# Reordering the weight blocks of a fused decoder layer on eight cores

## The chip, the cores and the metric

The kernel runs on all 8 cores of one Trainium2 chip. Each core computes 32 of the 256 rows of the output, and reads nearly all weights itself. The metric is the device time in microseconds of the slowest core. Three timed runs of the kernel before gave 665.49, 665.65 and 668.76 us, a median of 665.65 us.

## The reference

One decoder layer in fp32: a combined input projection feeds a spatial gating unit and a differential attention, an output projection joins them, then comes cross attention over a memory of 256 rows, and then a product-key expert mixer. Cut to what matters here:

```python
z = rmsnorm(h) @ w_in                       # 2048 x 5120
u, v = gelu(z[:2048]) -> (8 heads x 128 each)
out_sgu  = u * (w_s @ rmsnorm(v) + b_s)     # spatial gating
out_diff = rmsnorm(diff_attention(q, k, d, lam, rel_bias))
h = h + concat(out_sgu, out_diff) @ w_out   # 2048 x 2048
k, v = rmsnorm(mem) @ w_ckv                 # 2048 x 4096, 4 heads of 512
q = rmsnorm(rmsnorm(h) @ w_cq)              # 2048 x 2048
h = h + softmax(q k^T) v @ w_co
h = h + peer(rmsnorm(h), peer_wq, keys, U, V)   # top-16 experts of 8 heads
```

## The kernel before

Every projection is cut into blocks of 512 output columns, and a block into 8 units of 256 input rows (two chunks of 128). A unit is 512 KB of weights, and one DMA brings two units, 1 MB. The blocks have letters: `k`, `q`, `u`, `v` and `d` of `w_in` (keys, queries, the two halves of the gating unit, values of the differential attention), `c` (keys of the cross attention, from `w_ckv`), `o` of `w_out`, `x` of `w_cq` (queries of the cross attention), `y` (values, from `w_ckv`), `w` of `w_co`, `p` of `peer_wq`. There are 2 blocks each of k, q, u, v and d and 4 each of c, o, x, y, w and p.

The order is written out by hand in `SEGMENTS` (L59). Each name there stands for the next four units of its block, half a block; the text calls it a half. One list of steps results, and every engine walks through the same list (`each_unit`, L281).

- SyncE issues the weights in this order into a ring of 22 units, 11 transfers (`RAW`, L42). Transfer i waits until TensorE has used the units of transfer i-11 (L344 and the semaphore `used`), and until transfer i-4 has landed (`UNDER_WAY`, L48), so four are under way at most.
- TensorE multiplies unit after unit (`stream`). Blocks that all 256 rows need (k, c) and v (128 rows) are split into high and low parts: ScalarE makes `w_hi`, VectorE makes `w_lo`, and a unit is 12 matmuls (k, c) or 6 (v) of 512 columns. The other blocks multiply only the core's own 32 rows. Of these a unit of u, q, o, x, y, w or p is 2 matmuls of 512 columns, each shown as 2 rows in the profile, and a unit of d is 8 matmuls of 128 columns.
- What has to happen with a finished block (norms, transposes, scores, softmax) is `side(name, r)`: the part r of it is done r+1 units after the block's end, on each engine at the same step of the list. So the place of a block in the list also sets when its side work comes.

TensorE, VectorE and ScalarE take their instructions in order, so a wait in a side part also holds back the units behind it. GpSimd loads the memory rows (`natural`, 2 MB) when TensorE has read the rows of x for the last time. From step `MEM_FROM` (L294) on, these are transposed and may be split, ahead of block c0, the first that needs them.

After the last weight block a core gathers rows of the two expert tables; with the weights it reads 216.24 MB in all.

Of the kernel before, what the change touches and what calls it, by code (L numbers as in the profile page):

```python
# [14 lines left out]
ALU = mybir.AluOpType  # L15
# [40 lines left out]

SEGMENTS = ("k0 k0", "k1 q0 q1 k1 q0 q1", "v0 u0 v0 u0 v1 u1 v1 u1", "d0 d1 c0 d0 c0 d1",  # L59
            "o0 c1 o1 o0 c1 o1", "o2 c2 o3 o2 c2 o3", "c3 x0 x0 c3 x1 x1",  # L60
            *(f"{b} {b}" for b in ("x2", "x3", "y0", "y1", "y2", "y3", "w0", "w1", "w2", "w3", "p0", "p1", "pause", "p2", "p3")))
STEPS, _next = [], {}
for _b in " ".join(SEGMENTS).split():
    for _ in range(4):
# [4 lines left out]
AT = {unit: g for g, unit in enumerate(SCHEDULE)}  # L69
# [71 lines left out]
def hybrid_layer(nc, x_rows, x_first, w_first, x_own, mem, small, onehot, rel_bias, w_in, w_ckv, w_out, w_cq, w_co, peer_wq,  # L141
                 keys, peer_u, peer_v, out):
    sources = {"w_in": w_in, "w_ckv": w_ckv, "w_out": w_out, "w_cq": w_cq, "w_co": w_co, "peer_wq": peer_wq}
    ctx = ExitStack()
    with ctx:
# [18 lines left out]
        k_m = second[:, 0:2048].rearrange("p (b m c) -> p b m c", b=2, m=2)  # L164
# [26 lines left out]
        h, hg, stat = (sb(n, [P, KC, OWN]) for n in ("h", "hg", "stat"))  # L191
        sqo = sb("sqo", [P, KC, OWN])
        eights = sb("eights", [P, 4, 8, OWN])
        qT, qsq, mixed, uT = (eights[:, n] for n in range(4))
# [63 lines left out]
        u_scaled, u_gelu, gated = sem("u_scaled"), sem("u_gelu"), sem("gated")  # L258
# [32 lines left out]

        LAST_HN = max(AT[b, UNITS - 1] for b in ORDER if b[0] in "kv")

        MEM_FROM = AT["d0", 3]  # L294
        HN_UNITS = BY_STEP[LAST_HN]

        def split_ahead(name, r):
# [334 lines left out]
        def _(dve):  # L632
# [32 lines left out]
                    inverse(rsx[:]).then_inc(x_norm, 1)  # L665

            junk = logit[:].rearrange("p (b a) m -> p b (a m)", b=2)

            def spread(a, n):

# [98 lines left out]
            def side(name, r):  # L769
                kind, b = name[0], int(name[1])  # L770
# [4 lines left out]
                if name == "k1" and r in (3, 4):  # L775
                    m = r - 3
# [31 lines left out]
                if name == "v1" and r == 8:  # L808
                    dve.wait_ge(gating_ps, 1)
                    st.run(TT(mixed, ps[7][:, 0:8 * OWN].rearrange("p (h t) -> p h t", t=OWN), spread(smalls[:, SGG:SGG + SGU_H], OWN), ALU.mult))  # L810
                    st.run(TT(mixed, mixed, smalls[:, SGB:SGB + SGU_H * OWN].rearrange("p (h t) -> p h t", t=OWN), ALU.add))
                if name == "q1" and r in (10, 11):
                    a = r - 10
                    if a == 0:
                        dve.wait_ge(bias_in, 8 * 16)
                    dve.wait_ge(score_ps, 1)
                    st.run(TT(logit[:, 2 * a:2 * a + 2], ps[6 + a][:].rearrange("p (h k) -> p h k", h=2),
                              bias[:, 2 * a:2 * a + 2].rearrange("p h s k -> p h (s k)"), ALU.add))
                    if a == 1:
                        dve.tensor_reduce(mx, logit[:], AX.X, ALU.max, negate=True).then_inc(logit_max, 1)  # L820
# [19 lines left out]
                if name == "q1" and r == 14:  # L840
# [1 line left out]
                    st.run(dve.reciprocal(sm, sm))  # L842
                    st.run(TS(sm, sm, coef_c, None, ALU.mult))
                    TT(logit[:], logit[:], spread(sm, TOK), ALU.mult).then_inc(weights, 1)
                if name == "u1":
                    if r == 5:
                        dve.wait_ge(u_gelu, 1)
                        TT(stat[:, 0:8], uT, mixed, ALU.mult).then_inc(gated, 1)
                if name == "d1":
                    if r == 4:  # L850
                        dve.wait_ge(o_root, 1)
# [4 lines left out]
                if kind == "c":  # L856
                    if r == 0:
                        dve.wait_ge(evac, NUM[name] + 1)
                        for m in range(2):
                            dve.tensor_tensor_reduce(junk[:, m], k_m[:, b % 2, m], k_m[:, b % 2, m], 1.0, 0.0, ALU.mult, ALU.add,  # L860
                                                     css[:, 2 * b + m:2 * b + m + 1]).then_inc(c_sums, 1)
                    if r == 2:
                        dve.wait_ge(c_root, b + 1)
                        s_ = css[:, 2 * b:2 * b + 2]
                        st.run(inverse(s_))
                        for m in range(2):
                            k_ = k_m[:, b % 2, m]
                            TS(k_, k_, s_[:, m:m + 1], None, ALU.mult).then_inc(c_ready, 1)
                    if r == 6:
                        dve.wait_ge(c_turned, 2 * b + 2)  # L870
                        dve.tensor_copy(kT_m[:, 4 * b + 2:4 * b + 4].rearrange("p a m -> p (a m)"), ps[6][:]).then_inc(c_out_d, 1)
# [81 lines left out]
        def _(pe):  # L953
# [75 lines left out]
            def turn(name):  # L1029
# [11 lines left out]
                    ins = pe.matmul(ps[4][:, c * OWN:(c + 1) * OWN], y[:, a % 2, c * P:(c + 1) * P], four[:], start=True, stop=True)  # L1041
                ins.then_inc(turned, 1)

            def side(name, r):
                kind, b = name[0], int(name[1])
                if name in TURN and r == 2:
# [54 lines left out]
                    pe.matmul(ps[7][:, 0:8 * OWN], ones_v[:], qsq.rearrange("p h t -> p (h t)"), start=True, stop=True).then_inc(o_mean, 1)  # L1101
                if kind == "c" and r == 5:
                    pe.wait_ge(c_ready, 2 * b + 2)
                    if b:
                        pe.wait_ge(c_out_a, b)
                        pe.wait_ge(c_out_d, b)
                    if b == 3:
                        pe.wait_ge(x_exp, 1)
                    for a in range(2):
                        for c in range(2):  # L1110
                            for m in range(2):
                                at = c * TOK + m * P
                                ins = pe.transpose(ps[5 + a][:, at:at + P], k_m[:, b % 2, m, (2 * a + c) * P:(2 * a + c + 1) * P], ident[:])
                        ins.then_inc(c_turned, 1)
# [12 lines left out]
                if kind == "x":  # L1127
                    if r == 7:
                        pe.wait_ge(xq_ready, b + 1)
                        pe.wait_ge(c_out_a, 4 if b else 3)  # L1130
                        pe.wait_ge(c_out_d, 4 if b else 3)
                        if b:
                            pe.wait_ge(x_exp, b)
                        for c in range(4):
                            ins = pe.matmul(ps[6][0:OWN, 0:TOK], cq[:, c], kT_m[:, 4 * b + c], start=(c == 0), stop=(c == 3))
                        ins.then_inc(x_score, 1)
                    if r == 10:
                        pe.wait_ge(x_prob, b + 1)
                        for m in range(2):
                            ins = pe.matmul(ps[7][:, m * OWN:(m + 1) * OWN], cp[:, m * P:(m + 1) * P], ident[0:OWN, 0:OWN], start=True, stop=True)  # L1140
                        ins.then_inc(x_pT, 1)
                    if b % 2 and r in (12, 14):
                        n = (r - 12) // 2
                        if n == 0:
                            pe.wait_ge(x_pT_out, b + 1)
                            pe.wait_ge(c_out_a, 4)
                        if n == 1:
                            pe.wait_ge(x_ctx_g, b)
                        for k in range(8 * n, 8 * n + 8):
                            at = k % 8 * 2 * OWN  # L1150
                            for m in range(2):
                                ins = pe.matmul(ps[5][:, at:at + 2 * OWN], rows_of[:, k, m], pT[:, m], start=(m == 0), stop=(m == 1))  # L1152
                        ins.then_inc(x_ctx, 1)
# [112 lines left out]
```

## Time and profile before

| | us |
|---|---|
| median of three timed runs | 665.65 |
| the profiled execution, as timed | 669.12 |
| its span on the slowest core (core 6) | 667.3 |
| spans of the eight cores | 660.2 to 667.3 |
| TensorE busy | 471.8 (71%) |
| VectorE busy | 261.3 (39%) |
| ScalarE busy | 164.4 (25%) |
| GpSimd busy | 130.9 (20%) |
| read from HBM per core | 216.24 MB |

The profiled execution lies 3.5 us above the median of the timed runs, and 1.8 us of it lie outside the span. Read the engines' shares together with where they lie: TensorE is busy nine tenths of nearly every slice up to 350 us and three to five tenths afterwards.

### The profile page before, as it was taken

What the parts mean: (1) busy time and instruction counts of PE and PEld (TensorE: products, weight loads), DVE (VectorE), ACT (ScalarE), POOL (GpSimd) and SP (SyncE); (2) the same over time, 40 slices, a digit from 0 to 9 for tenths busy, and PEclk for the clock granted to TensorE, in tenths of its full rate; (3) what the DMA queues carried; (4) which work ended last, traced back from release to release, by engine and by line L of the source; (5) the groups of instructions that cost most, each with busy time, mean ns of one, the idle gap of its engine ahead of it and who ended that gap; (6) DMA issues with size and microseconds to landing.
All of it is one profiled execution on the core that took longest, in us unless ns stands there. A gap on an engine that the chain in (4) does not pass through costs nothing.

```text
span 667.3 us, 6829 instructions; the slowest of 8 cores (660.2 to 667.3 us)
## 1 busy us (share of the span) xinstructions
PE 471.8 (71%) x2670; PEld 265.1 (40%) x2670; DVE 261.3 (39%) x434; ACT 164.4 (25%) x272; POOL 130.9 (20%) x120
## 2 busy tenths in 40 slices
PE   5998798999999999999996658861453233232333
PEld 4875366778666667646562213230230000000000
DVE  2633585346544236232210000152576433534343
ACT  4526356256633234132400001030020000000000
POOL 2202200010000101000000000003643454545441
PEclk9998798999999699999997686785565555555555
DMA  8999999999999999999999999999999999999995
GB/s 241 336 341 318 323 330 343 336 332 331 332 339 340 338 328 334 335 337 333 338 332 336 337 327 339 335 328 313 292 323 332 331 321 331 325 330 333 330 336 188
DMA packets 31056, 216.96 MB, mean 325 GB/s; under 512 B 3741, under 2 KB 3749, under 8 KB 5168
## 3 DMA queue, kind: packets, MB, share of 16 engines
q1 hardware_dynamic: 21168, 146.74, 65.7%
q0 software_dynamic: 9856, 69.79, 32.0%
q8 instruction: 21, 0.34, 0.2%
q14 instruction: 11, 0.09, 0.0%
HBM read 216.24 MB, written 0.27 MB: 324 GB/s over the span
## 4 chain that ended last, share of the span: by engine, by line
DMA 56%; PE 31%; DVE 8%; issue 3%; ACT 2%; POOL 0%; POOLq 0%; SPq 0%; ACTq 0%; DVEq 0%
DMA raw<-in_w_in 9%; DMA raw<-in_w_co 8%; DMA place<-in_peer_u,index 8%; PE ps L1015 7%; DMA raw<-in_peer_u,index 7%; PE ps L999 5%; PE ps L1000 4%; PE ps L1001 4%; DMA raw<-in_w_out 4%; DMA raw<-in_peer_wq 4%; DMA second<-in_peer_v,index 4%; DMA raw<-in_w_ckv 4%; DMA second<-in_peer_u,index 4%; PE ps L1152 2%; PE ps L1041 2%
## 5 line engine op out<-in xcount | busy, mean ns | idle before, releaser
L643 DVE TENSOR_TENSOR w_lo<-raw,w_hi 128x1024 fp32r<-128x1024 f32 x64 | 78.5, 1235 | 69.0 <-ACT w_hi L459 67.9
L999 PE MATMUL ps<-w_hi,hn_hi 128*128 128x512 f32 x224 | 95.4, 426 | 3.3 <-DVE w_lo L643 3.0
L1000 PE MATMUL ps<-w_lo,hn_hi 128*128 128x512 f32 x224 | 90.5, 404 | 0.0
L1001 PE MATMUL ps<-w_hi,hn_lo 128*128 128x512 f32 x224 | 90.3, 403 | 0.0
L459 ACT ACTIVATE w_hi<-raw 128x1024 fp32r<-128x1024 f32 x64 | 66.9, 1056 | 65.8 <-PE ps L1001 37.8
L1015 PE MATMUL ps<-raw,hg 128*32 128x512 f32 x384 | 68.6, 679 | 10.9 <-DMA raw<-in_peer_wq 10.2
L1015 PE MATMUL ps<-raw,stat 128*32 128x512 f32 x256 | 50.3, 767 | 17.0 <-DMA raw<-in_w_co 17.0
L423 POOL TENSOR_TENSOR sqo<-h 128x128 f32<-128x128 f32 x8 | 3.6, 456 | 265.0 <-DVE h L713 265.0
L999 PEld LDWEIGHTS ps<-w_hi,hn_hi 128*128 128x128 f32 x224 | 43.9, 196 | 25.4 <-issue 9.3
L618 ACT ACTIVATE act_u<-act_u 128x1 f32<-128x1 f32 x32 | 6.5, 203 | 191.4 <-DVE act_u L767 191.4
L1041 PE MATMUL ps<-four,y 128*128 128x32 f32 x192 | 32.7, 322 | 27.8 <-ACT y L502 27.8
L1041 PEld LDWEIGHTS ps<-four,y 128*128 128x128 f32 x192 | 30.9, 242 | 46.8 <-issue 46.4
L1188 PE MATMUL ps<-place,picked 128*32 128x512 f32 x80 | 18.5, 1012 | 43.7 <-DMA place<-in_peer_v,index 39.3
L1001 PEld LDWEIGHTS ps<-w_hi,hn_lo 128*128 128x128 f32 x224 | 43.9, 196 | 10.1
L1188 PE MATMUL ps<-second,picked 128*32 128x512 f32 x80 | 18.9, 1010 | 40.8 <-DMA second<-in_peer_v,index 36.2
L1000 PEld LDWEIGHTS ps<-w_lo,hn_hi 128*128 128x128 f32 x224 | 44.0, 197 | 8.1
L767 DVE CUSTOM_DVE_ANT_0 place<-place,natural 128x2048 f32<-128x2048 f32 x14 | 32.1, 2291 | 37.2 <-DMA place<-in_peer_u,index 37.2
L502 ACT ACTIVATE y<-ps 128x512 f32<-128x512 f32 (+1 forms) x26 | 14.7, 567 | 106.7 <-PE ps L1015 106.7
L443 POOL DMA_INDIRECT place<-in_peer_u,index x14 | 27.3, 1953 | 52.4 <-DVE index L753 29.4
L767 DVE CUSTOM_DVE_ANT_0 raw<-raw,natural 128x2048 f32<-128x2048 f32 x10 | 22.9, 2293 | 32.7 <-DMA raw<-in_peer_u,index 32.7
L1015 PEld LDWEIGHTS ps<-raw,hg 128*32 128x32 f32 x384 | 13.4, 117 | 38.5 <-issue 25.8
L1188 PE MATMUL ps<-raw,picked 128*32 128x512 f32 x56 | 13.1, 991 | 21.6 <-DMA raw<-in_peer_v,index 17.8
(216 smaller groups left out, 537.2 us busy)
## 6 DMA issues: line engine op xcount, KB each, us to landing
raw<-in_w_in SPq DMA_DIRECT2D x39, 1024.0 KB, 12.8
raw<-in_w_ckv SPq DMA_DIRECT2D x32, 1024.0 KB, 12.6
raw<-in_w_out SPq DMA_DIRECT2D x16, 1024.0 KB, 12.6
raw<-in_w_cq SPq DMA_DIRECT2D x16, 1024.0 KB, 12.7
raw<-in_w_co SPq DMA_DIRECT2D x16, 1024.0 KB, 12.6
raw<-in_peer_wq SPq DMA_DIRECT2D x16, 1024.0 KB, 12.6
natural<-in_mem POOLq DMA_DIRECT2D x2, 1024.0 KB, 11.5
natural<-in_x_rows SPq DMA_DIRECT2D x3, 512.0 KB, 13.1
```

The lines of the kernel that those rows point to most:

```text
L443: pool.indirect_dma_start(out=slots[i % SLOTS], out_offset=None, in_=peer_u if kind == "u" else peer_v, in_offset=bass.IndirectOffsetOnAxi ...
L459: act.activation(w_hi[:, n % NH], raw[:, PLACE[b, r] % RAW], ACT.Copy).then_inc(hi_done, 1)
L502: act.activation(y[:, TURN[name] % 2, 0:cols], ps[bank][:, 0:cols], ACT.Copy).then_inc(evac, 1)
L643: TT(w_lo[:, at], raw[:, at], w_hi[:, NTH_UNIT[b, r] % NH].bitcast(F32), ALU.subtract).then_inc(lo_done, 1)
L767: dve.tensor_tensor_reduce(row, row, x4, 1.0, 0.0, ALU.mult, ALU.add, act_u[:, n:n + 1]).then_inc(dotted, 1)
L999: pe.matmul(o, sh, wh, start=(k == 0), stop=False)
L1000: pe.matmul(o, sh, wl, start=False, stop=False)
L1001: ins = pe.matmul(o, sl, wh, start=False, stop=(k == KC - 1))
L1015: ins = pe.matmul(ps[bank][q], s, raw[:, i % RAW, kk * NB:(kk + 1) * NB], start=(k < 4), stop=(k >= KC - 4))
L1041: ins = pe.matmul(ps[4][:, c * OWN:(c + 1) * OWN], y[:, a % 2, c * P:(c + 1) * P], four[:], start=True, stop=True)
L1152: ins = pe.matmul(ps[5][:, at:at + 2 * OWN], rows_of[:, k, m], pT[:, m], start=(m == 0), stop=(m == 1))
L1188: ins = pe.matmul(ps[0][OWN * s:OWN * (s + 1)], picked[:, n % 4], slots[i % SLOTS][:, s * NB:(s + 1) * NB], start=False, stop=(n == PICKS ...
```

## The change

Blocks move in the list. The two halves of v1 stood among those of u1, and now stand among the d blocks. The first half of v0 now comes after the first of u0. The keys of the cross attention, c0 to c3, stood from between the d blocks to before x1, and now run from between o1 and o0 to just before the last half of x3. Every block has the same units, bytes and matmuls as before. With the blocks their side work moves. Five edits go along with it:

- `MEM_FROM` becomes step 3 of o0 in place of step 3 of d0.
- The product of the gated half (`stat[:, 0:8]`) moves from the side work of u1 to the end of that of v1, which is now the later of the two.
- The squares of c's keys are written to `eights` in place of `logit`, as scratch space.
- The waits for free PSUM banks 5 and 6 before c's transposes, x's scores and x's context are now made by one helper, which waits for all earlier users of these banks in the program's order.
- A count of what has been asked for stands in the place of the constants in these waits.

```diff
-SEGMENTS = ("k0 k0", "k1 q0 q1 k1 q0 q1", "v0 u0 v0 u0 v1 u1 v1 u1", "d0 d1 c0 d0 c0 d1",
-            "o0 c1 o1 o0 c1 o1", "o2 c2 o3 o2 c2 o3", "c3 x0 x0 c3 x1 x1",
+SEGMENTS = ("k0 k0", "k1 q0 q1 k1 q0 q1", "u0 v0 u0 v0 u1 u1", "v1 d0 v1 d1 d0 d1",
+            "o0 o1 c0 o0 c0 o1", "o2 c1 o3 o2 c1 o3", "c2 x0 x0 c2 x1 x1", "x2 c3 x2 x3 c3 x3",
...
-        MEM_FROM = AT["d0", 3]
+        MEM_FROM = AT["o0", 3]
...
+            c_junk = eights[:].rearrange("p (b a) h t -> p b (a h t)", b=2)
...
+                    dve.wait_ge(u_gelu, 1)
+                    TT(stat[:, 0:8], uT, mixed, ALU.mult).then_inc(gated, 1)
...
-                if name == "u1":
-                    if r == 5:
-                        dve.wait_ge(u_gelu, 1)
-                        TT(stat[:, 0:8], uT, mixed, ALU.mult).then_inc(gated, 1)
...
+            asked = {"c": 0, "x": 0, "ctx": 0}
+
+            def banks_free():
+
+                for s, n in ((c_out_a, asked["c"]), (c_out_d, asked["c"]), (x_exp, asked["x"]), (x_ctx_g, asked["ctx"])):
+                    if n:
+                        pe.wait_ge(s, n)
...
                     pe.wait_ge(c_ready, 2 * b + 2)
-                    if b:
-                        pe.wait_ge(c_out_a, b)
-                        pe.wait_ge(c_out_d, b)
-                    if b == 3:
-                        pe.wait_ge(x_exp, 1)
+                    banks_free()
+                    asked["c"] += 1
...
                         pe.wait_ge(xq_ready, b + 1)
-                        pe.wait_ge(c_out_a, 4 if b else 3)
-                        pe.wait_ge(c_out_d, 4 if b else 3)
-                        if b:
-                            pe.wait_ge(x_exp, b)
+                        assert asked["c"] > b and asked["x"] == b
+                        banks_free()
+                        asked["x"] += 1
...
                             pe.wait_ge(x_pT_out, b + 1)
-                            pe.wait_ge(c_out_a, 4)
-                        if n == 1:
-                            pe.wait_ge(x_ctx_g, b)
+                        banks_free()
+                        asked["ctx"] += 1
```

SyncE's queue before, from the end of the first stretch of `w_in` to the fourth pair of `w_ckv` (`x2` is two transfers, half a block; `w_ckv` here is a c block, `w_in` a d block, `w_out` an o block, `w_cq` an x block):

```order
L360 DMA raw<-in_w_in 128x2048 x33
L360 DMA raw<-in_w_ckv 128x2048 x2
L360 DMA raw<-in_w_in 128x2048 x2
L360 DMA raw<-in_w_ckv 128x2048 x2
L360 DMA raw<-in_w_in 128x2048 x2
L360 DMA raw<-in_w_out 128x2048 x2
L360 DMA raw<-in_w_ckv 128x2048 x2
L360 DMA raw<-in_w_out 128x2048 x4
L360 DMA raw<-in_w_ckv 128x2048 x2
```

The same place in SyncE's queue now:

```order
L360 DMA raw<-in_w_in 128x2048 x37
L360 DMA raw<-in_w_out 128x2048 x4
L360 DMA raw<-in_w_ckv 128x2048 x2
L360 DMA raw<-in_w_out 128x2048 x2
L360 DMA raw<-in_w_ckv 128x2048 x2
L360 DMA raw<-in_w_out 128x2048 x4
L360 DMA raw<-in_w_ckv 128x2048 x2
```

All of `w_in` and two halves of `w_out` now stand ahead of the first c block. The number of transfers and their sizes stay as they are.

TensorE before, where the transposes of c3 (L1113) stand; around them are the units of x1 (L1015, two per unit), the mean and the score of x0 (L1125 and L1135) and its probabilities' transpose (L1140):

```order
L1015 MATMUL ps3<-raw,hg 32x512 x4
L1125 MATMUL ps7<-bias,ones_c 128x32 x4
L1015 MATMUL ps3<-raw,hg 32x512 x4
L1135 MATMUL ps6<-second,bias 32x256 x4
L1015 MATMUL ps3<-raw,hg 32x512 x4
L1113 MATMUL ps5<-ident,second 128x128 x4
L1113 MATMUL ps6<-ident,second 128x128 x4
L1015 MATMUL ps3<-raw,hg 32x512 x2
L1140 MATMUL ps7<-ident,bias 128x32 x2
```

TensorE now, where the transposes of c3 (L1118 by the new numbering) stand; around them are units of y0 (L1014), and behind them the turn (L1040), the mean (L1130) and the score (L1139) of x3:

```order
L1014 MATMUL ps2<-raw,logit 32x512 x4
L1118 MATMUL ps5<-ident,second 128x128 x4
L1118 MATMUL ps6<-ident,second 128x128 x4
L1014 MATMUL ps2<-raw,logit 32x512 x2
L1040 MATMUL ps4<-four,y 128x32 x4
L1014 MATMUL ps2<-raw,logit 32x512 x6
L1130 MATMUL ps7<-bias,ones_c 128x32 x4
L1014 MATMUL ps2<-raw,logit 32x512 x4
L1139 MATMUL ps6<-second,bias 32x256 x4
```

The last of c's side work has moved from beside x1 to beside y0, ahead of the score of x3 that needs it.

## Rows read from the trace of the kernel before

**Rows 1.** The page: span, DMA and traffic in 40 slices, queues, chain by engine.

```profile
span 667.3 us, 6829 instructions; the slowest of 8 cores (660.2 to 667.3 us)
DMA  8999999999999999999999999999999999999995
GB/s 241 336 341 318 323 330 343 336 332 331 332 339 340 338 328 334 335 337 333 338 332 336 337 327 339 335 328 313 292 323 332 331 321 331 325 330 333 330 336 188
q1 hardware_dynamic: 21168, 146.74, 65.7%
HBM read 216.24 MB, written 0.27 MB: 324 GB/s over the span
DMA 56%; PE 31%; DVE 8%; issue 3%; ACT 2%; POOL 0%; POOLq 0%; SPq 0%; ACTq 0%; DVEq 0%
```

**Rows 2.** Stretches of core 6: busy us (instructions), TensorE clock, DMA share, GB/s.

```profile
120.00:160.00 40.00, 39.93 (x314) 29.83 (x314) 18.34 (x30) 17.28 (x27) 3.05 (x3) 1.00 0.99 332
160.00:350.00 190.00, 183.57 (x1186) 120.54 (x1184) 68.85 (x122) 67.52 (x101) 6.36 (x9) 0.97 1.00 335
220.00:230.00 10.00, 10.00 (x31) 6.36 (x28) 1.92 (x3) 0.40 (x2) 1.76 (x2) 0.56 0.99 342
```

**Rows 3.** The same stretches of core 2.

```profile
120.00:160.00 40.00, 39.93 (x319) 30.36 (x318) 16.31 (x28) 17.23 (x27) 3.05 (x3) 1.00 0.99 318
160.00:350.00 190.00, 183.96 (x1211) 122.23 (x1209) 71.90 (x126) 69.29 (x105) 6.35 (x9) 1.00 1.00 337
```

**Rows 4.** SyncE's waits on core 6 from 110 to 170 us: total, times, longest.

```profile
SPq L356 <- DMA raw<-in_w_in: 32.6, 12, 5.3
SPq L360 <- PE ps L1001: 7.1, 2, 5.3
SPq L360 <- PE ps L1015: 3.9, 2, 2.8
```

**Rows 5.** SyncE's waits for TensorE on core 6 from 170 to 350 us.

```profile
SPq L360 <- PE ps L1001: 2.1, 4, 1.3
SPq L360 <- PE ps L1015: 0.6, 2, 0.3
SPq L360 <- PE ps L1006: 0.3, 1, 0.3
```

**Rows 6.** SyncE's issues on core 6: start, length, transfers; landing from one line's view.

```profile
104.40 15.43 SPq L360 DMA_DIRECT2D raw<-in_w_in  x6
294.04 46.99 SPq L360 DMA_DIRECT2D raw<-in_w_ckv  x16
344.60 3.72 SPq L360 DMA_DIRECT2D raw<-in_w_co  x2
DMA to landing us min/median/max: 11.0/12.7/22.9
```

**Rows 7.** TensorE on core 6 in order of time: start, length, line, operation.

```profile
140.81 1.93 PE L1015 MATMUL ps<-raw,hg 128*32 128x512 f32 x16
148.62 1.96 PE L1006 MATMUL ps<-raw,second 128*32 128x128 f32 x64
191.25 0.39 PE L999 MATMUL ps<-w_hi,hn_hi 128*128 128x512 f32 x1
193.97 0.39 PE L999 MATMUL ps<-w_hi,hn_hi 128*128 128x512 f32 x1
222.72 1.92 PE L1015 MATMUL ps<-raw,stat 128*32 128x512 f32 x4
293.40 1.05 PE L1015 MATMUL ps<-raw,hg 128*32 128x512 f32 x4
320.43 1.88 PE L1015 MATMUL ps<-raw,logit 128*32 128x512 f32 x9
357.36 1.06 PE L1015 MATMUL ps<-raw,stat 128*32 128x512 f32 x8 [2.10 <-DMA raw<-in_w_co]
```

**Rows 8.** TensorE's waits on core 6 from 160 to 350 us.

```profile
PE ps L1113 <- DVE second L868: 3.3, 2, 1.9
PE ps L1135 <- DVE bias L893: 2.1, 3, 1.2
```

More of the change, by code:

```diff
@@ L52 @@
 PICKS = ROUNDS * TOPK
-SEGMENTS = ("k0 k0", "k1 q0 q1 k1 q0 q1", "v0 u0 v0 u0 v1 u1 v1 u1", "d0 d1 c0 d0 c0 d1",
-            "o0 c1 o1 o0 c1 o1", "o2 c2 o3 o2 c2 o3", "c3 x0 x0 c3 x1 x1",
-            *(f"{b} {b}" for b in ("x2", "x3", "y0", "y1", "y2", "y3", "w0", "w1", "w2", "w3", "p0", "p1", "pause", "p2", "p3")))
+SEGMENTS = ("k0 k0", "k1 q0 q1 k1 q0 q1", "u0 v0 u0 v0 u1 u1", "v1 d0 v1 d1 d0 d1",
+            "o0 o1 c0 o0 c0 o1", "o2 c1 o3 o2 c1 o3", "c2 x0 x0 c2 x1 x1", "x2 c3 x2 x3 c3 x3",
+            *(f"{b} {b}" for b in ("y0", "y1", "y2", "y3", "w0", "w1", "w2", "w3", "p0", "p1", "pause", "p2", "p3")))
 STEPS, _next = [], {}
@@ L859, in side @@
                         for m in range(2):
-                            dve.tensor_tensor_reduce(junk[:, m], k_m[:, b % 2, m], k_m[:, b % 2, m], 1.0, 0.0, ALU.mult, ALU.add,
+                            dve.tensor_tensor_reduce(c_junk[:, m], k_m[:, b % 2, m], k_m[:, b % 2, m], 1.0, 0.0, ALU.mult, ALU.add,
                                                      css[:, 2 * b + m:2 * b + m + 1]).then_inc(c_sums, 1)
```

## The prediction

> **What bounds the kernel now.** I read the page first. The DMA engines are busy nine tenths or more in every full slice after the first, and 216.24 MB in 667.3 us are 324 GB/s [rows 1]. TensorE is as busy as they are up to 350 us, so the page alone doesn't say which of the two holds the end. The chain by engine gives DMA 56% and TensorE 31% [rows 1], and by its list of lines the TensorE part lies where the split blocks are. That share misleads: a chain may follow TensorE back while the transfers are flowing all the same. The question is whether the DMA engines ever ran dry because TensorE was late in freeing the ring.
>
> Two views answer it. The stretches give a DMA share of 0.99 to 1.00, with 332 GB/s from 120 to 160 us and 335 from 160 to 350 on core 6 [rows 2]. SyncE's waits show how late TensorE was: on core 6 SyncE waits for a freed slot 11.0 us in all from 110 to 170 us, at most 5.3 at once [rows 4], and 3.0 us in the 180 us after that, at most 1.3 [rows 5]. When such a wait begins, up to four transfers are still under way. One transfer takes 3.11 us of the stream (16 issues from 294.04 over 46.99 us, less the last one's 0.33, are 15 steps) [rows 6], so a wait of 5.3 us leaves two of the four. The stream did not run dry. The kernel is bound by its bytes.
>
> **How far TensorE trails.** I call trail the time from a transfer's landing to TensorE's last use of it. SyncE begins to wait for TensorE at 11 - 4 = 7 transfers, 21.8 us. The stream runs dry only at 11 transfers, 34.2 us. From the rows: u1's last transfer is the second of six issued from 104.40 on, so at 107.4, and lands 12.7 us later (the median) at 120.1. TensorE is through with u1 at 140.81 + 1.93 = 142.7, a trail of 22.6. The sixth, the first half of d1, is issued at 119.5, lands at 132.2 and is used up at 150.6, a trail of 18.4. The first of y0 is issued at 294.04, lands at 306.7 and is used at about 321, a trail of some 15. The first of w0 lands at 357.3, and TensorE has been waiting 2.10 us for it: the trail is gone [rows 6, 7].
>
> **The change, part by part.**
>
> *Bytes and arithmetic: nothing.* The same transfers and matmuls stand in another order. The sum therefore starts at zero, and is about waits only.
>
> *What a half costs TensorE against the stream.* Four units are two transfers, 6.2 us. A c half takes 4 x 2.72 = 10.9 us (twelve split matmuls from 191.25 to 193.97), so the trail grows by 4.7. A v half has half the matmuls, 5.4 us, and the trail shrinks by 0.8. A half of u, q, o, x or y is 1.9 us (16 rows in 1.93) and a half of d 2.0 (64 rows in 1.96), so the trail shrinks by 4.3 [rows 7].
>
> *v1 among the d blocks.* At equal places of the stream one v half fewer is behind TensorE while u1 is being worked through, and a light half stands for it: 5.4 - 1.9 = 3.5 us less trail. SyncE's longest wait of 5.3 should fall to 1.8, and the 11.0 us in all to about 2. What does that give? Core 6 moved 332 GB/s in the 40 us around these waits against 335 to 337 behind them, which is (336 - 332) / 336 x 40 = 0.5 us. Core 2 moved 318 there against 337, 2.3 us [rows 2, 3], but core 2 isn't the slowest. The part is worth between 0 and -2.3 us; I take -0.5, that of the slowest core.
>
> *The gating's product and v1's norm.* They now come later, beside the last d halves, and o0 needs the product. Between the end of v1 and o0 stand three d halves, 18.7 us of stream against about 6 of matmuls. The product is one small VectorE instruction and its input from u1 is old by then: 0.
>
> *c0 later.* When the second half of v1 and the first of d1 are done, the same blocks are behind TensorE as before at that place, so the trail is again 18.4. Then come d0, d1, o0 and o1, four light halves where before c0, d0, c0, d1 stood: 18.4 - 4 x 4.3 = 1.2. TensorE catches up with the stream and may wait for it, up to 3 us with the second memory load (as long as a transfer) ahead. In itself that costs nothing, since the stream goes on. The memory's transposes and first splits come five units ahead of c0, as before. That is 5 x 1.56 = 7.8 us of stream, and up to 3 us of wait if that is too little. Both go into the trail, not into the time.
>
> *The stretch c0 to c3 and x2, x3.* Up to the end of x3 both kernels hold the same blocks, and before TensorE had no wait for data on that way. So the trail at y0 is that of before, 15, plus what TensorE waited near c0 (0 to 3, or 6 with the splits), less the waits in the side work that a c unit now covers. Before these were 3.3 us for c's keys and 2.1 for x's scores [rows 8]. That is 10 to 21 us; I take 16. It stays under the 21.8 at which SyncE begins to wait: 0 us. The end of this cover would be 34.2.
>
> *c3's side work beside y0.* Its transposes now wait on VectorE with only the last half of x3 and two units of y0 between, as they did at other blocks with waits of up to 1.9 us [rows 8]. The score of x3 needs their copies and stands 16 rows of units, a turn and a mean further on, so it isn't held. 0 to 2 us of trail, 0 of time. Sixteen light halves of y and w follow, and each takes 4.3 off.
>
> *The helper's waits.* They name earlier users of banks 5 and 6, the last of which stand many units before each place. The nearest is x's score after c3's transposes, just counted. Bounds 0 to 1 us of trail, 0 of time. Behind a held TensorE wait the units, and SyncE only past the limit above.
>
> Sum: -0.5 us on the profiled execution's 669.12 (span 667.3 and 1.8 around it), 668.6. That execution is 0.5% above the median of the timed runs, so on their scale 665.65 - 0.5, or 665.2 us.
>
> **A rule that speaks against it.** Core 6 ran TensorE at a granted clock of 0.56 from 220 to 230 us, nearly all of it at the lower level of 1.2 GHz, after it had waited for VectorE at c's transposes. Four rows of a light unit then took 1.92 us against 1.05 at 2.4 GHz [rows 2, 7]. The Trainium skill, "TensorE: Matmul & The Clock Gate", section "Part 1: The HAM clock gate", says that the half-rate state is the default and that only activity releases it, so a TensorE that idles starts its next work at 1.2 GHz. By that rule catching up with the stream ahead of c0 isn't free; without it the sum is the one above.
>
> **The rivals.**
>
> *The stream starves at c3.* TensorE falls to 1.2 GHz when it catches up, c0 starts at that clock, and it happens again in the waits of x's side work. Ten us at half clock put 5 us on the trail. From 16 to 34.2 there are 18 us, so it takes about 36 us at the lower clock; from there each further 10 us cost 5 of time. With 46 us of it the time is 665.2 + 5 = 670 us. For it speaks that before only had such a stretch at all, and that c and x work now lie closer together. Against it: before had one such stretch of about 10 us in 230 (the clock from 160 to 350 was 0.97 on average, 1.00 on core 2) [rows 2, 3], and still trailed by only 15 at its end.
>
> *The freed queue carries more.* With four transfers always under way the whole stretch from 120 to 350 runs at the 339 GB/s of the best slices of the page [rows 1], against 332 and 335: (7 x 40 + 4 x 190) / 339 = 3.1 us, with the 0.5 above not counted again, 662.5 us; with a like gain of the other cores at their worst stretch a little less, 661.5. Against it: from 170 us on SyncE's queue was already full, and the rate was 335.
>
> *The change doesn't relieve the ring.* The waits at 127 to 142 us come from the attention's side work of q1, which stays at its place, and they remain. Then nothing moves: 665.7 us. For it speaks that this work, not v, is most of the trail there; against it, that 3.5 us of v are certainly gone.
>
> **How the numbers follow.** A difference below 0.5%, 3.3 us, can't be told from none here. Chances: the forecast 0.74, the ring not relieved 0.09, the freed queue 0.10, starved 0.07. All of the first two lie within 0.5%. Of the third I count all as faster by over 0.5% and of the fourth all as slower: 0.10, 0.83, 0.07. The range is made by the two bounds, core 2's gain for all cores and a bit of the third case below (662.5), and above the spread of the timed runs themselves, whose highest was 668.8: 662.5 to 668.5.
>
> **What would show it.** In the profile after: SyncE's waits for TensorE between 110 and 170 us fall from 11.0 to about 2 us; TensorE has waits for `raw` near 160 us, for the first time since the start; the DMA share stays at 0.99 or 1.00 up to 350 us; SyncE's waits for TensorE from 290 to 350 stay under 3 us in all; the traffic is 216.24 MB. I would be wrong if the DMA share fell below 0.97 in any stretch between 160 and 350, or if the rate there rose above 338.

## The result and the profile after

The changed kernel takes 679.71 us (median of 9 runs, 678.70 to 682.17) against 666.99 for the kernel before on the same chip. The ratio is 1.0195, with a 95% interval of 1.0164 to 1.0227: slower by 13 us. Where later runs on other chips show cores at a lower mean TensorE clock, and longer times with it, the text gives the clock beside the time. The forecast of 665.2 us with a range to 668.5 was wrong, and the forecast of no change too.

The page of the profile after, in the lines that answer to [rows 1] (the row of DMA is the busy share of 40 equal slices in tenths, GB/s what they moved, the last line the engines' shares of the chain of waits):

```profile
span 680.9 us, 6833 instructions; the slowest of 8 cores (671.6 to 680.9 us)
DMA  8999999889999999999599999999999999999996
GB/s 231 334 331 324 310 339 334 277 257 313 338 342 340 336 334 339 334 337 302 198 290 330 337 334 337 339 330 337 317 330 339 331 324 334 334 332 335 332 333 217
HBM read 216.24 MB, written 0.27 MB: 318 GB/s over the span
DMA 58%; PE 24%; DVE 7%; issue 6%; ACT 2%; POOL 1%; SPq 1%; POOLq 0%; ACTq 0%
```

The bytes are the same. The traffic has two holes that the kernel before has not: 277 and 257 GB/s in the eighth and ninth slices (119 to 153 us), and 302, 198 and 290 GB/s around 335 us. Note that the chain's share of TensorE has fallen from 31% to 24% although TensorE is what opened both holes. The stretches of core 6 show their size. Each row has the window, its length, the busy time of PE, PEld, DVE, ACT and POOL with their counts of instructions, the granted clock, the DMA share and GB/s:

```profile
120.00:160.00 40.00, 39.22 (x277) 27.88 (x279) 14.97 (x21) 15.11 (x22) 2.24 (x3) 0.96 0.87 270
160.00:300.00 140.00, 128.29 (x805) 85.52 (x798) 61.30 (x98) 51.76 (x79) 7.17 (x10) 0.93 0.99 337
300.00:350.00 50.00, 49.57 (x294) 34.09 (x293) 15.46 (x32) 17.35 (x26) 0.00 (x0) 1.00 0.82 265
```

Against the 337 GB/s between them, the first hole is (337 - 270) / 337 x 40 = 8.0 us of lost stream and the second (337 - 265) / 337 x 50 = 10.7 us. Measured against the same 337 GB/s, the kernel before had lost 1.7 us up to 350 us [rows 2]. The spans differ by 13.6 us, less than the holes alone would give, because the gathers at the end gave some back: from the last weight transfer's landing to the end they took 201.6 us, against 204.7 before.

SyncE's waits from 110 to 170 us, which answer to [rows 4] (sum in us, count, longest):

```profile
SPq L360 <- PE ps L1014: 18.5, 6, 7.3
SPq L360 <- PE ps L1000: 15.4, 4, 6.0
SPq L356 <- DMA raw<-in_w_in: 11.2, 4, 5.3
```

and from 290 to 360 us:

```profile
SPq L360 <- PE ps L1014: 28.5, 12, 5.2
SPq L360 <- PE ps L1000: 18.9, 4, 6.0
```

SyncE waited 33.9 us for TensorE in the two first rows of the first stretch, where before it waited 11.0. What is new is that the waits follow each other so closely that the four transfers under way thin out. By issue and landing of each transfer, at every issue of core 6 between 131 and 151 us and between 326 and 342 us only one earlier transfer was still under way, and the landings came up to 9.2 us apart instead of 3.1. By issue, landing and last use, the trail on core 6 reached 37.0 us in the first stretch (27.8 before) and 36.1 at c3 in the second (22.5 at c3 before). At y0 it was 32.2 us, against 15.2. The ring holds 34.2 us of stream.

Why did TensorE trail? Its own waits from 60 to 104 us:

```profile
PE ps L1040 <- ACT y L502: 7.6, 1, 7.6
PE ps L1070 <- DVE second L786: 4.2, 1, 4.2
PE ps L998 <- DVE w_lo L643: 3.1, 1, 3.1
```

The first two were shorter before (the lines have other numbers there):

```profile
PE ps L1041 <- ACT y L502: 3.3, 1, 3.3
PE ps L1062 <- DVE second L785: 1.5, 1, 1.5
```

L1040 is the turn of q0 (its transposition by small matmuls), and L502 the copy of q0 out of PSUM, a ScalarE instruction of 0.6 us; it is the first of its kind in the trace, and q0 ends before q1. The expectations of the experiments call it q1's. It wasn't slow, it was late. ScalarE in order of time:

```profile
78.90 2.00 ACT L459 ACTIVATE w_hi<-raw 128x1024 fp32r<-128x1024 f32 x2 [16.40 <-DMA raw<-in_w_in]
80.81 1.25 ACT L512 ACTIVATE second<-ps,rsx 128x512 f32<-128x512 f32 x2
81.95 0.59 ACT L502 ACTIVATE y<-ps 128x512 f32<-128x512 f32 x1
```

The same place before:

```profile
71.90 2.00 ACT L459 ACTIVATE w_hi<-raw 128x1024 fp32r<-128x1024 f32 x2 [10.76 <-DMA raw<-in_w_in]
```

ScalarE stood idle for 16.40 us, and began as v0's first transfer landed. At the end of k1 the function `split_ahead` asks for the next two units that need a split. These are v0's, wherever they stand. Before, two halves of q and then v0 followed, and v0 landed at 71.9 us. Now a half of u0 stands between too, 6.2 us of stream more, and v0 lands at 78.9. The copies of k1 and of q0 are queued behind the split. This is the look-ahead that the experiments are about.

### The profile page after: what moved, and what is told of

It reads as the page before. It is cut to its first block, busy times and chain, and to the rows that moved or that the text cites. A ratio compares the mean times of both kernels' runs of the same rounds, so it can differ in the third digit from the quotient of the medians.

```text
span 680.9 us, 6833 instructions; the slowest of 8 cores (671.6 to 680.9 us)
## 1 busy us (share of the span) xinstructions
PE 473.3 (70%) x2670; PEld 266.7 (39%) x2670; DVE 261.6 (38%) x434; ACT 161.0 (24%) x269; POOL 131.1 (19%) x120
## 4 chain that ended last, share of the span: by engine, by line
DMA 58%; PE 24%; DVE 7%; issue 6%; ACT 2%; POOL 1%; SPq 1%; POOLq 0%; ACTq 0%
DMA raw<-in_w_in 11%; DMA raw<-in_w_co 8%; DMA raw<-in_peer_u,index 7%; PE ps L1014 6%; DMA raw<-in_w_ckv 5%; DMA place<-in_peer_u,index 5%; DMA second<-in_peer_u,index 5%; PE ps L998 4%; DMA raw<-in_w_out 4%; DMA raw<-in_peer_wq 4%; DMA place<-in_peer_v,index 4%; PE ps L999 3%; PE ps L1000 3%; DMA third<-in_peer_v,index 2%; DMA second<-in_peer_v,index 2%
## 5 line engine op out<-in xcount | busy, mean ns | idle before, releaser
L1014 PE MATMUL ps<-raw,hg 128*32 128x512 f32 x384 | 71.0, 715 | 10.3 <-DMA raw<-in_peer_wq 10.3
L1014 PE MATMUL ps<-raw,stat 128*32 128x512 f32 x256 | 46.9, 715 | 17.5 <-DMA raw<-in_w_co 17.5
L998 PEld LDWEIGHTS ps<-w_hi,hn_hi 128*128 128x128 f32 x224 | 43.6, 195 | 31.5 <-issue 12.9
L1040 PE MATMUL ps<-four,y 128*128 128x32 f32 x192 | 32.0, 318 | 31.3 <-ACT y L502 31.3
L1040 PEld LDWEIGHTS ps<-four,y 128*128 128x128 f32 x192 | 30.7, 240 | 50.0 <-issue 49.5
L502 ACT ACTIVATE y<-ps 128x512 f32<-128x512 f32 (+1 forms) x26 | 14.8, 569 | 103.7 <-PE ps L1014 98.1
L443 POOL DMA_INDIRECT place<-in_peer_u,index x14 | 27.3, 1953 | 50.0 <-DVE index L754 28.6
L1014 PEld LDWEIGHTS ps<-raw,hg 128*32 128x32 f32 x384 | 13.4, 119 | 36.5 <-issue 22.6
```

Source lines behind the costliest of these rows:

```text
L443: pool.indirect_dma_start(out=slots[i % SLOTS], out_offset=None, in_=peer_u if kind == "u" else peer_v, in_offset=bass.IndirectOffsetOnAxi ...
L502: act.activation(y[:, TURN[name] % 2, 0:cols], ps[bank][:, 0:cols], ACT.Copy).then_inc(evac, 1)
L998: pe.matmul(o, sh, wh, start=(k == 0), stop=False)
L1014: ins = pe.matmul(ps[bank][q], s, raw[:, i % RAW, kk * NB:(kk + 1) * NB], start=(k < 4), stop=(k >= KC - 4))
```

## The experiments

The theories: **A**, the look-ahead. Splits are asked for two split units ahead, across any number of light halves, and ScalarE blocks what is queued behind them until a far transfer lands. **B**, cover: the attention's side work had matmuls of v beside it and now has not. **C**, the late c blocks themselves carry TensorE past the ring. Ratios are against the kernel before on the same chip. In all runs with the cap described below the line numbers of the kernel are two higher.

**One thing undone: v0 ahead of u0.**

```diff
-SEGMENTS = (..., "u0 v0 u0 v0 u1 u1", ...
+SEGMENTS = (..., "v0 u0 v0 u0 u1 u1", ...
```

> The changed kernel with one thing undone: the first half of v0 stands ahead of the first half of u0 again. In the changed kernel ScalarE sits idle until v0's first transfer lands at 78.9 us (71.9 before), and the evacuation of q1, queued behind that split, makes TensorE wait 7.6 us (3.3 before). Theory A (the splits look two split units ahead, across light halves, and hold up what is queued behind them): the 7.6 falls to about 3.3 and the 4.2 behind it to 1.5, the stream's low stretch from 130 to 150 us (202 and 280 GB/s) comes back to over 300, and the time falls by 4 to 8 us from 679.7. The second low stretch (320 to 350 us) stays. Rival B (the attention's side work lacks the cover of v1, which now comes later): no more than 2 us, the waits move but stay.

Measured: 677.63 us, ratio 1.0253 (1.0157 to 1.0349). Nothing came back, though the wait of 7.6 did fall, to 4.3. A new one ends at 115 us. TensorE's and ScalarE's rows:

```profile
PE ps L1014 <- ACT second L506: 9.1, 1, 9.1
```

```profile
111.09 2.00 ACT L459 ACTIVATE w_hi<-raw 128x1024 fp32r<-128x1024 f32 x2 [13.28 <-DMA raw<-in_w_in]
113.11 1.28 ACT L506 ACT_TABLE_LOAD   x1
114.40 0.69 ACT L506 ACTIVATE second<-ps,rsx 128x512 f32<-128x512 f32 x1
```

It is the same mechanism at the next place. After v0's last unit come three light halves (u0, u1, u1) and then v1, whose first transfer lands at 111.1 us. v0's own copy out of PSUM (L506) waits behind that split. I had counted the undoing of one swap as undoing the mechanism. The size of the forecast missed, and B isn't refuted by this run alone.

**The kernel before with only that swap.**

```diff
-"v0 u0 v0 u0 v1 u1 v1 u1"
+"u0 v0 u0 v0 v1 u1 v1 u1"
```

> The kernel before with one thing added: the first half of u0 stands ahead of the first half of v0. v1 and all c blocks stay where they were. Theory A: TensorE's wait for q1's evacuation grows from 3.3 to some 7.6 us, the trail at the end of u1 from 23 to some 30 us, SyncE waits up to 10 us near 140 us and the stream loses 1 to 4 us: 668 to 671 us. Rival B: nothing moves, within 1 us of before.

Measured: 668.64 us against 658.99, ratio 1.0106 (1.0032 to 1.018). The swap alone makes the first hole, and costs 7 to 10 us (by the ratio and by the medians), where the expectation was that the stream loses 1 to 4. The profiled execution's stretches on core 2, and TensorE's waits:

```profile
120.00:160.00 40.00, 39.73 (x266) 29.79 (x268) 17.66 (x26) 16.07 (x28) 3.05 (x3) 0.97 0.74 240
160.00:300.00 140.00, 135.36 (x880) 94.93 (x874) 65.42 (x104) 57.94 (x81) 6.36 (x9) 1.00 1.00 338
300.00:350.00 50.00, 48.62 (x364) 29.94 (x364) 10.41 (x30) 14.47 (x27) 0.00 (x0) 1.00 1.00 338
```

```profile
PE ps L1041 <- ACT y L502: 11.2, 1, 11.2
PE ps L1062 <- DVE second L785: 4.2, 1, 4.2
```

One hole, at the first place, and none at the second. v1 stayed at its place here, so B, the missing cover of v1, can't explain it.

**The front of before, the c blocks late.** `"v0 u0 v0 u0 v1 u1 v1 u1", "d0 d1 d0 d1"`, then as in the changed kernel.

> The changed kernel with the whole front undone: u and v stand as before (v0 u0 v0 u0 v1 u1 v1 u1), then d0 d1 d0 d1; the c blocks stay spread over o0 to x3. If the two low stretches have causes of their own: the first (130 to 150 us) is gone, the second (320 to 350 us, 198 GB/s at its worst) stays and costs some 7 to 10 us on its own, 673 to 676 us. If the second only inherits the first one's delay, both go and the time is that of before, 667.

Measured: 668.68 us, ratio 1.0122 (1.005 to 1.0195). The first stretch is whole on core 7, the slowest (337 GB/s), and the second is not:

```profile
300.00:350.00 50.00, 49.14 (x307) 31.32 (x309) 14.54 (x35) 16.89 (x29) 0.00 (x0) 1.00 0.80 259
```

The holes are made separately. Each costs about 1%, the changed kernel has both, and 1.0106 and 1.0122 together give a little more than its 1.0195. In this kernel too TensorE's longest wait after 165 us is of theory A's kind: VectorE's part of x's norm is queued behind the split of c3's first units. TensorE's row in that execution, with the wait's sum in us, its count and the longest:

```profile
PE ps L1130 <- DVE bias L885: 7.2, 1, 7.2
```

**A cap on the look-ahead.** Order as in the changed kernel, but a unit is split no more than six units ahead:

```diff
             n = min(BY_STEP[g] + LEAD, HN_UNITS if g < MEM_FROM else len(SPLIT_UNITS))
+            while n > BY_STEP[g] and AT[SPLIT_UNITS[n - 1]] > g + 6:
+                n -= 1
```

> The changed kernel, in which a unit is split no more than six units ahead of its use (now two split units ahead, however many light units lie between). Order, bytes and matmuls are as in the changed kernel. Theory A: ScalarE no longer sits in front of a transfer that hasn't landed, TensorE's waits of 7.6, 4.2 (near 80 us) and 4.1 (near 283 us) fall below 3, and the time falls by 6 to 13 us. Rival B (side work without cover): under 2 us. Rival C (c blocks crowd the end of the stretch, TensorE is simply over its time): the first low stretch goes, the second stays, 672 to 676 us.

Measured: 663.62 us against 658.99, ratio 1.0061 (1.0033 to 1.009). Run again on another chip: 1.0039 (0.9996 to 1.0081).

> Again the changed kernel with the cap of six units on the look-ahead, on the same chip as the two that follow: 1.006, trail at y0 about 25 us.

Two lines of code take back 1.3 of the 1.95%, about 9 us, without moving a block. That is A's size, and far above the 2 us that B allowed. The stretches (core 7):

```profile
120.00:160.00 40.00, 37.86 (x411) 28.41 (x410) 16.25 (x23) 12.69 (x20) 3.05 (x3) 1.00 0.99 337
300.00:350.00 50.00, 49.08 (x326) 31.94 (x322) 15.27 (x35) 16.31 (x29) 0.00 (x0) 1.00 0.89 295
```

The first hole is closed, and the second shrinks from 10.7 us of lost stream to 6.2. The waits did not all fall as expected. The 7.6 went, and so did the 4.1 near 283 us, but the 4.2 near 80 us became one of 8.8 at the transposes of k (L1072), since the cap lets the copies of k1 and q0 go first and then waits for v0 all the same.

The second stretch also shows at what trail the loss begins. On core 5 of this run the trail never passed 31.5 us and on core 7 never 29.2, both under the 34.2 of the ring, and yet the stream is thin. Core 5, and the landings of three transfers that core 7 issued from 319.7 to 328.9 us:

```profile
300.00:350.00 50.00, 49.09 (x323) 31.79 (x319) 15.39 (x34) 16.24 (x29) 0.00 (x0) 1.00 0.88 292
DMA to landing us min/median/max: 5.8/7.1/7.6
```

A transfer that is issued late lands 5.8 us later at the earliest of these, while the full stream brings one every 3.1 us. So the stream thins before the whole ring is waiting for TensorE: by these rows from a trail of about 34.2 - 5.8 = 28 us, an estimate. The landings bear it out. Over all cores of ten runs (the kernels before and after, both swaps of u0 and v0, the front of before, the cap twice, cap and front on its second chip, c3 lightened, c3 late), for issues from 200 to 352 us, a landing followed the one before it by 3.1 us on the mean where the slot's last transfer had trailed by less than 26 us, by 3.4 where it had trailed by 26 to 28, by 3.8 at 28 to 32 and by 4.7 at 32 to 34.

**Cap and front together**, and the **cap on the kernel before**. Both ran on two chips, since on the first most cores ran TensorE at a mean clock of about 0.75 instead of 0.79, in these two and in the next two kernels below.

> Front as before (v0 u0 v0 u0 v1 u1 v1 u1, d0 d1 d0 d1) and splits no more than six units ahead, the c blocks spread as in the changed kernel. With the front undone alone the ratio to before was 1.012, with the cap alone 1.006. Theory A: the front has no share left once the cap is there, so this is again 1.006. Rival: the front has a cost besides the look-ahead; then 1.000 to 1.003.

> The kernel before with splits no more than six units ahead. It also has ScalarE idle before a transfer's landing (until 71.9 us for v0), with 3.3 us of wait on TensorE. Its stream has no low stretch, so by the view that bytes bound it nothing can be won: within 2 us of before. If waits of TensorE cost time in themselves, 2 to 4 us faster.

> Again the kernel with the front of before and the cap of six units, since TensorE's clock was lower on most cores (0.75 against 0.79) when it ran first. Front without any further cost: 1.006, as with the cap alone. Front with a cost besides the look-ahead: 1.000 to 1.003.

> Again the kernel before with the cap of six units, for the same reason. Bound by its bytes: within 2 us of before.

Measured for cap and front: 1.0187 (1.0085 to 1.029) on the first chip, and 1.0059 (1.0038 to 1.0081) on the second. The second is the same as with the cap alone: behind the cap the order of u and v has no cost left. The cap on the kernel before gave medians of 684.34 us against 672.02 on the first chip and 681.69 against 666.55 on the second, with single runs from 665.00 to 699.90, and its expectation can't be judged by them. Its profiled execution on the second chip, spans 659.5 to 663.2 us, shows a full stream at both places on its slowest core (335 GB/s in 120 to 160 and 300 to 350). The latest issues there were 3.9 us late at the first place, but on core 5 one near 242 us was 6.8 late, with 322 GB/s from 240 to 300. Nothing in that one execution speaks for a gain.

**The changed kernel again**, as a control on that first chip.

> The changed kernel itself, beside the variants of it, since the ratio may differ from chip to chip. Expected: 1.0195 within 0.005 against the kernel before, both low stretches (130 to 150 us, 320 to 350 us).

Measured: 688.28 us against 672.02, about 1.024, without an interval. Its core 7, which kept a clock of 0.785, has both holes at the same places (275 and 268 GB/s).

**c3 forward.**

```diff
-"c2 x0 x0 c2 x1 x1", "x2 c3 x2 x3 c3 x3"
+"c2 x0 x0 c2 c3 x1", "x1 c3 x2 x2 x3 x3"
```

> The changed kernel with c3 alone moved forward (c2 x0 x0 c2 c3 x1, x1 c3 x2 x2 x3 x3), so that its first half follows c2's with no light half between and ScalarE has nothing to wait for there. Theory A (look-ahead over light halves): TensorE's wait of 4.1 us near 283 us goes. Since TensorE's matmuls up to y0 are the same, the trail at y0 falls from 32 only by waits and half-clock time saved, to some 25 us, and the second low stretch shrinks: 5 to 8 us faster than the changed kernel. Theory C (the c blocks end too close to the limit of the ring, whatever waits there are): c3 earlier raises the trail earlier, the low stretch moves forward to some 300 us and stays as deep, within 2 us of the changed kernel.

> The changed kernel with both cures: splits no more than six units ahead, and c3 moved forward (c2 x0 x0 c2 c3 x1, x1 c3 x2 x2 x3 x3). The cap alone gave a ratio of 1.006 with a trail of about 25 us at y0 and SyncE up to 8 us late, so a shallow second low stretch (295 GB/s from 300 to 350 us). Theory A with waits alone: c3's place adds nothing once the cap is there, 1.006 again. Theory C (the place of c3 sets the peak of the trail): between 0.998 and 1.003.

Measured without the cap: 685.57 us, ratio 1.0198 (0.9967 to 1.0429), which decides nothing. On its two cores with a clock of 0.79 the trail at y0 was 28.0 and 28.3, against 34.0 and 32.8 on the like cores of the changed kernel there, so about 5 us less, as A has it. Measured with the cap: 1.0074 (1.0056 to 1.0092). With the cap the place of c3 gains nothing.

**TensorE lightened.** Front of before, late c blocks, and c3 without the third of its products (32 matmuls of 96).

```diff
-                            ins = pe.matmul(o, sl, wh, start=False, stop=(k == KC - 1))
+                            if name != "c3":
+                                ins = pe.matmul(o, sl, wh, start=False, stop=(k == KC - 1))
```

> Front of before and c blocks spread as in the changed kernel (ratio 1.012, trail 32.7 us at y0, SyncE up to 13.5 us late), but c3 leaves out the third of its three products (32 of 96 matmuls, 7.3 us of TensorE), so its keys are less exact. Bytes, order and waits stay. If TensorE's trail past the ring's 34 us is what starves the stream, each us taken off TensorE ahead of y0 comes off the time until SyncE is no more than some 9 us late: trail at y0 about 25, late about 6, ratio 1.003 to 1.007. If the low stretch at 320 to 350 us came from the transfers themselves (y's weights, the cores drawing together), the time stays at 1.012.

Measured: 668.70 us against 666.55, ratio 1.0021 (0.9967 to 1.0074), where the same order with whole c3 had 1.0122. The trail at y0 is 24.7 to 25.8 on the eight cores (31.7 to 33.3 with c3 whole), and SyncE's latest issue is late by 5.7 to 7.3 us (13.2 to 15.0). Seven us off TensorE took seven off the trail. The two ratios' intervals just touch, so it is the trails and the stream that carry the point: the slowest core now moved 309 GB/s from 300 to 350 us, where it had moved 259. The second hole is TensorE's trail and not a slowness of the transfers.

**Only c3 late, only c0 late**, both with the cap, for the 0.6% that the cap leaves. The first keeps the order of before up to o3 (with `MEM_FROM` and the scratch space of c0 to c2 as before) and then has x0 x0 x1 x1 x2 c3 x2 x3 c3 x3. The second has d0 d1 d0 d1 o0 o1, then c0 o0 c0 c1 o1 c1 c2 o2 c2 o3 o2 o3, then as before.

> Order of before up to o3, with the cap of six units; only c3 stands late, among x2 and x3 as in the changed kernel. c0 comes early as before, so TensorE never catches up with the stream ahead of it. Theory D (the remaining 0.6% is time that TensorE loses near c0: it catches up, waits 4 us for the first splits and starts at the lower clock): trail at y0 15 to 19, ratio within 0.002 of 1. Theory C (late c3 itself): trail at y0 25 or more, 1.004 or more.

> The counterpart, with the cap: c0 stands as late as in the changed kernel (after o0 and o1), then c0 to c3 follow closely, so that c3 ends where it ended before. Theory D: TensorE catches up and waits ahead of c0, and the trail peaks over 28 us during c2 or c3; ratio 1.004 to 1.010. Theory C: c3 is not late, so 1.000 to 1.002.

Measured: c3 late 1.006 (1.0028 to 1.0092), c0 late 1.03 (1.0201 to 1.0399). In the second, half of the cores ran at a clock of 0.76; on the four others the trail peaked at 33 to 35 us around c2 and was down to 17 to 19 at y0, and core 5 lost 7% of its rate from 240 to 300 us (314 GB/s). So a late c0 with dense c blocks behind it makes a hole as well, only earlier; its price can't be read from this ratio, and the forecasts of both theories for it (1.010 at most) missed. For c3 late, the fourth theory of its expectation, D, named the wrong outcome: the trail at y0 was 24 to 27, not 15 to 19, though TensorE never caught up ahead of c0. That is C's outcome in numbers (a trail of 25 or more, 1.004 or more). But the rows don't give it to the place of c3 alone. TensorE's and ScalarE's (core 1):

```profile
PE ps L1141 <- DVE bias L894: 10.1, 2, 9.7
```

```profile
276.67 1.06 ACT L461 ACTIVATE w_hi<-raw 128x1024 fp32r<-128x1024 f32 x1 [11.49 <-DMA raw<-in_w_ckv]
277.63 0.27 ACT L623 ACTIVATE rq<-ps,eps 128x32 f32<-128x32 f32 x1
```

With five light halves ahead of c3 TensorE comes so close to the stream that c3's first transfer hasn't landed when the cap lets its split be asked for, and the look-ahead blocks x0's norm (L623) even with the cap. So c3 late is enough for the remaining 0.6%, by this wait and by its place together; what c0 late adds in the changed kernel, and what of the 0.6% is the wait's, stays open.

## Why the prediction was wrong

*What bounds the kernel: right. At what trail it starves: mis-sized.* The kernel before is bound by its bytes, and a trail costs nothing up to some size. I put that size at the whole ring, 34.2 us. The execution after doesn't test it, since its trail passed 34 in both holes (37.0 and 36.1). The run with the cap does: seven of its eight cores, with peaks from 27.3 to 31.5 us, moved only 292 to 315 GB/s from 300 to 350 us, and the one with a peak of 24.7 moved 328. I had left out that a transfer which is issued late still needs 5.8 us to land. SyncE's waits start at 21.8 us of trail, and the loss starts at some 28. The kernel before already touched that size in its first stretch: core 2 peaked at 31.0 us there, with the 318 GB/s of [rows 3].

*v1 among the d blocks: the step that failed first.* I took 3.5 us off the trail for a v half that comes later, and costed the move of u0 ahead of v0 at nothing, without a word. Only matmuls were counted. The trail at u1's end went from 23.4 us (22.6 by my estimate from the median landing) to 33.3 instead of down. What I should have asked is what each engine does next in its own order. The row for it was in my hands: before, TensorE already waited 3.3 us for q0's copy, with ScalarE idle until a transfer landed. A fact of the code (two split units ahead, wherever they are) and that row together give the cost: v0 one light half later is 6.2 us more of landing, and the measured wait grew by 4.3 us, with 2.7 more behind it. Moving v1 alone does the same at v1 (the 9.1 us in the run with v0 ahead of u0), so both moves of this front fail at the same step.

*c0 later: right in the mechanism, wrong in the account.* TensorE did catch up with the stream, with a trail of 3.3 us ahead of c0, and waited 2.9 us for the first splits of c0, whose transfer landed only at 174.9 us. I said that this costs nothing in itself, and counted at most 6 us of it.

*The stretch c0 to x3: mis-sized.* The trail at y0 was to be 10 to 21 us, and was 32.2. From the use of d1's first half to that of y0's, TensorE took 184.2 us instead of 170.9, with the same matmuls for the stream. That time in the kernel before, and after:

```profile
150.60:321.50 170.90, 165.43 (x1017) 112.06 (x1018) 69.75 (x117) 65.12 (x95) 6.36 (x9) 0.97 0.99 335
160.90:345.10 184.20, 172.25 (x1034) 116.34 (x1023) 75.30 (x126) 68.38 (x103) 6.35 (x9) 0.94 0.95 320
```

TensorE is idle for 12.0 us after against 5.5 before (6.5 more). Some 3 us are side work that stood ahead of that span before (the gating and the first memory transposes). The rest, some 4 us, I put down to the clock (0.94 against 0.97); it is a remainder and was not measured by itself. Cover that I had deducted (up to 5 us) didn't come: x0's side work met the look-ahead to c3 and waited 4.1 us.

*The rival of starvation at c3* named the place and the limit, and got 0.07. It wanted 36 us at the lower clock for it. By the mean clocks of the two rows above core 6 had some 22 us of it, against 10 before (an estimate: twice the missing share of the clock, times the length). The clock played a part but a smaller one:

```profile
80.00:90.00 10.00, 3.75 (x16) 1.98 (x16) 9.54 (x11) 3.35 (x6) 4.00 (x2) 0.50 1.01 333
210.00:220.00 10.00, 7.02 (x24) 3.73 (x24) 4.50 (x12) 2.32 (x4) 0.80 (x2) 0.62 0.99 335
280.00:290.00 10.00, 5.88 (x29) 2.78 (x29) 5.97 (x14) 5.02 (x7) 0.00 (x0) 0.70 0.99 339
```

Each of these stretches of core 6 after has both an idle TensorE and a granted clock near 1.2 GHz for much of it. The wait comes first, and the clock adds to it. The Trainium skill, "TensorE: Matmul & The Clock Gate", section "Part 1: The HAM clock gate", gives the half rate as the state of an idle TensorE. These rows agree with it. The mistake was to look for idleness only where TensorE catches up with the stream, and not where it waits for other engines.

*The signs that I gave.* SyncE's waits from 110 to 170 us were to fall to 2 us and rose to 33.9 in the two rows shown above; SyncE's waits for TensorE from 290 to 350 were to stay under 3 us and were 47.4 up to 360; the DMA share was to stay at 0.99 and was 0.87 from 120 to 160 and 0.82 from 300 to 350. These said it at a glance. The waits of TensorE for `raw` near 160 us didn't come: it waited for the splits of c0 instead.

## What to carry to other kernels

When work is prepared ahead "by n items of its kind", moving other work in between stretches the look-ahead in time, and an in-order engine then blocks at a load that hasn't landed, with urgent short work queued behind it. Before moving a block, read for each in-order engine what it asks for next and when that lands; a matmul count says nothing about it. And in a kernel with a ring between stream and compute, a lag is free only up to the ring's depth less the time that a late transfer needs to land (here about 28 us of 34), and costs more and more beyond. So a few waits of 3 to 10 us on TensorE, long before a peak of the lag, can cost 1% there.

## What was unexpected in the hardware

The kernel before took 658.99, 666.55, 666.99, 667.49 and 672.02 us (medians) in its five sets of runs. Cap and front gave 1.0187 on one chip and 1.0059 on another. A kernel whose trail lies near the ring's limit depends on TensorE's clock more than one with a short trail. With cap and front, six cores at a clock of 0.74 to 0.76 trailed by 42 to 44 us at y0 (the two others of that run, at 0.76 to 0.77, by 33 to 34), and on the second chip, at 0.79 to 0.80, the cores trailed by 22 to 27. On the first chip its cores took 675.6 us (median) at a clock of 0.74 to 0.77 and 655.7 at 0.79 to 0.80, a difference of 19.9. The kernel before isn't free of it: 664.7 against 654.8 us there, 9.9. So the ratio of two orders of blocks has to be taken at like clocks.
